# Three constant tables made on GpSimd and a coarser load of x in an eight-core decoder layer

## Chip, cores and metric

One Trainium2 chip, all 8 of its cores. Each core runs the same program on its own 128 of the 1024 tokens; nothing is exchanged between cores. The metric is the device time of the slowest core in microseconds (us).

## What is computed

One decoder layer with two token mixers that run from one input projection, and a layer norm at the end. Cut to what matters here:

```python
mod = silu(c) @ w_ada + b_ada                     # 2048 x 6144 weights, one vector c
shift, scale, gate = split(mod, 3)
u = x * (1 + scale) + shift                       # x: 1024 x 2048
h = u @ w_in                                      # 2048 x 8704
y_pool = pool_mixer(p_in, w_grp, pool_scale) * silu(p_gate)   # trailing means over 2, 4, 8, 16 tokens, minus the token
y_attn = sliding_window_attention(q, k, v, sinks) * silu(a_gate)   # window 128, blocks of 128, softmax with a sink
merged = sigmoid(g_pool) * (y_pool @ w_pool_up) + sigmoid(g_attn) * (y_attn @ w_attn_up)
out = layernorm(2 ** 0.25 * x + gate * (merged @ w_out), ln_g, ln_b)
```

Everything is float32.

## The kernel before

**The stream.** Each core needs all the weights. They are laid out as one stream of loads of 1 MB (128 partitions, rows of 8 KB) into `raw`, a ring of eight slots (`RAW = 8`). SyncE (SP) issues them in a fixed order, `STREAM`; load n goes to slot n % 8 and waits at L320 until load n - 8 has been used: a load of `w_ada` (called mod below) when VectorE has reduced it (`mod_made`), any other (called w) when TensorE has multiplied with it (`w_used`). The stream begins mod 0, mod 1, w 0, mod 2, mod 3, w 1, and so on, so load 8 waits for mod 0, load 9 for mod 1 and load 10 for w 0. A wait of SP holds back all loads behind it.

**The first stage** (16 steps k). VectorE reduces two mod loads into columns (L482), scales and shifts x into `u_full` (L522, in place over `x_in`), and TensorE multiplies w k with it in float32 (L781 to L786). After every fourth step there are two further loads of weights (L793). Ahead of step 0 TensorE spreads columns to rows by matmuls with the identity `ident` (L743): first `c_act` (the activated c, from which ScalarE copies `c2`, which L482 needs), then 40 of `columns_sb` (pooling scale, ln_g, ln_b). Only then it turns the first chunk of x (L738, `x_turned`), and VectorE waits for that at L522.

**The later stages.** Each load is split by ScalarE (L344) and VectorE (L505) into a high and a low part, and TensorE does three products with them (L726, L727, L731). Between these lie scores (masked in L555 on VectorE, which reads `mask`), softmax, pooling (L848 and L849 on TensorE, which read `band` and `band_halo`), the gates, and at the end the layer norm on VectorE.

**The small tensors.** At the start SP loads the columns and the identity, 64 KB; ScalarE's queue loads x in four parts of 512 KB (rows of 4 KB, of a tensor whose rows are 16 KB apart), then `consts` (416 KB: the pooling band, its halo part, the mask) and the sinks:

```python
            sp.dma_start(columns_sb[:], cols_in).then_inc(cols_landed, 16)          # L302
            sp.dma_start(ident[:], identity).then_inc(ident_landed, 16)             # L303
            act.dma_start(x_chunk[:, 0:4], xt[:, 0:4]).then_inc(x_landed[0], 16)    # L331
            act.dma_start(cst, consts).then_inc(cst_landed, 16)                     # L334
```

GpSimd does nothing in the kernel before.

Of the kernel before, what the change touches and what calls it, by code (L numbers as in the profile page):

```python
# [37 lines left out]
PW = 1024  # L38
# [6 lines left out]
WINDOW = 128  # L45
# [8 lines left out]
MASKED = -1e30  # L54
# [55 lines left out]
HALO = max(POOL_WINDOWS)  # L110
# [1 line left out]
AT_Z = (68, 70)  # L112


def hybrid_layer(nc, xt, cols_in, identity, consts, sinks, w_stream, w_grp, out):
    with ExitStack() as ctx:
        def sb(name, shape, dt=F32):
            return ctx.enter_context(nc.sbuf_tensor(name, shape, dt))
# [1 line left out]
        def sem(name):  # L120
            return ctx.enter_context(nc.semaphore(name))
# [8 lines left out]
        with nc.sbuf_tensor("early", [P, PW + 6 * P + 4 * HALO], F32) as early:  # L130
            pass
        y_t = sb("y_t", [P, 2, NK, T], F32R)
        x_in = sb("x_in", [P, NK * 2 * T])
# [3 lines left out]
        ident = sb("ident", [P, P])  # L137
# [17 lines left out]
        band_halo = cst[:, 6 * P:]  # L155
# [31 lines left out]

        landed = [sem(f"landed{n}") for n in range(RAW)]
        cols_landed = sem("cols_landed")
        x_landed = [sem(f"x_landed{n}") for n in range(4)]  # L190
# [5 lines left out]
        ident_landed = sem("ident_landed")  # L196
        c_spread = sem("c_spread")
        c2_made = sem("c2_made")
        pscale_spread = sem("pscale_spread")
# [98 lines left out]
        block = ctx.enter_context(nc.Block())  # L298

        @block.sync  # L300
        def _(sp):
            sp.dma_start(columns_sb[:], cols_in).then_inc(cols_landed, 16)  # L302
            sp.dma_start(ident[:], identity).then_inc(ident_landed, 16)  # L303
            for n, tile in enumerate(STREAM):
                if n >= RAW:

                    last = STREAM[n - RAW]
                    sp.wait_ge(mod_made if last[0] == "mod" else w_used, last[1] + 1)
                if tile == ("w", NW - 1):
                    sp.dma_start(raw[:, n % RAW, 0:FRONT], w_stream[:, n, 0:FRONT]).then_inc(landed[n % RAW], 16)  # L310
                elif tile == ("mod", 3 * NK - 1):
                    for i in range(LAST_PARTS):
                        sp.dma_start(raw[:, n % RAW, part_cols(i)], w_stream[:, n, part_cols(i)]
                                     ).then_inc(part_landed[i], 16)
                    w = SLOT_OF["w", NW - 1]
                    for h in range(2):
                        sp.dma_start(raw[:, w % RAW, half_cols(h)], w_stream[:, w, half_cols(h)]
                                     ).then_inc(half_landed[h], 16)
                else:
                    sp.dma_start(raw[:, n % RAW], w_stream[:, n]).then_inc(landed[n % RAW], 16)  # L320
                if tile == ("w", N1 + 8):
# [5 lines left out]
            sp.wait_ge(stored, 64)  # L327

        @block.scalar
        def _(act):  # L330
            act.dma_start(x_chunk[:, 0:4], xt[:, 0:4]).then_inc(x_landed[0], 16)  # L331
            for n in range(1, 4):
                act.dma_start(x_chunk[:, 4 * n:4 * n + 4], xt[:, 4 * n:4 * n + 4]).then_inc(x_landed[n], 16)
            act.dma_start(cst, consts).then_inc(cst_landed, 16)  # L334
            act.dma_start(sink[:], sinks[0].partition_broadcast(P)).then_inc(sink_landed, 16)

            def split_w(m):
# [21 lines left out]
            for k in range(NK):  # L359

                if k < 4:
                    act.wait_ge(x_turned, k + 1)
                    nc.scalar.copy(z[:, k * NB:(k + 1) * NB], ps[:, 7]).then_inc(x_copied, 1)
                act.wait_ge(u_made, k + 1)
                nc.scalar.copy(u_own[:, 0, k], u_full[:, k, T:]).then_inc(u_hi, 1)  # L365

            def evacuate():

# [101 lines left out]
        def _(dve):  # L470
# [42 lines left out]
            for k in range(NK):  # L513

                mod_column(2 * k)
                if k:
                    split_u(k - 1)
                mod_column(2 * k + 1)
                dve.wait_ge(x_landed[k // 4], 16)
# [27 lines left out]
            def maxima(kh):  # L547

                dve.wait_ge(scores_done, kh + 1)
                dve.wait_ge(cst_landed, 16)  # L550
                dve.wait_ge(sink_landed, 16)
                wait(dve, probs_turned, kh - 1)
                for j, (kvh, g) in enumerate(heads_of(kh)):
                    h = kvh * QG + g
                    ins = nc.vector.tensor_tensor_reduce(  # L555
                        out=prob[:, kh % 2, j], in0=ps[:, 4 + j // 2, j % 2 * 2 * T:(j % 2 + 1) * 2 * T], in1=mask,
                        scale=HD ** -0.5, scalar=sink[:, h:h + 1], op0=ALU.add, op1=ALU.max,
                        accum_out=negmax[:, h:h + 1])
# [157 lines left out]
            for n in range(4):  # L716
                cols = slice(n * NB, (n + 1) * NB)
# [5 lines left out]
        def _(pe):  # L723
# [19 lines left out]
                return nc.tensor.matmul(ps[:, bank, at * P:(at + 1) * P], column.broadcast_to([P, P]), ident[:],  # L743
                                        start=True, stop=True)

            pe.wait_ge(ident_landed, 16)
            pe.wait_ge(c_made, 1)
            for n in range(4):
                for j in range(4):
# [18 lines left out]
            for m, (stage, chunk, k) in enumerate(WEIGHTS[:N1]):  # L768
                if stage == "first" and k < 4:

                    pe.wait_ge(x_landed[k], 16)
# [228 lines left out]
def shape_constants(core):  # L1000


    t = np.arange(T)
    source = np.arange(-T, T)[:, None]
    band = np.zeros((2 * T, len(POOL_WINDOWS), T), np.float32)
# [4 lines left out]
    rel = T + t[:, None] - np.arange(2 * T)  # L1010
    seen = (rel >= 0) & (rel < WINDOW) & (np.arange(2 * T) + (core - 1) * T >= 0)
    mask = np.where(seen, 0.0, MASKED)
    halo = np.eye(4, dtype=np.float32)[:, None, :, None] * band[T - 32:T, :, :HALO]
    return np.concatenate([band[T:].reshape(T, -1), mask, halo.reshape(T, -1)], axis=1).astype(np.float32)


# [53 lines left out]
```

## Time and profile before

| | us |
|---|---|
| median of 3 runs | 493.35 (493.2 to 493.94) |
| the profiled execution | 493.63 |
| its span on the slowest core (core 0) | 491.8 |
| spans of the eight cores | 487.6 to 491.8 |
| TensorE busy | 415.3 (84%) |
| VectorE busy | 333.4 (68%) |
| ScalarE busy | 188.5 (38%) |
| GpSimd busy | 0.2 |
| moved by DMA | 160.21 MB |

The span runs from the first to the last instruction of a core. The execution's own time is 1.8 us more than the longest span. Busy times say how long an engine had work, not which of them the others waited for.

### The profile page before, as it was taken

The page shows a single profiled execution, that of the slowest core. Times are in us where ns is not written, and L with a number is a line of the kernel's source. Part 1 is how long each engine was busy: PE and PEld are TensorE (multiplying, and loading weights), DVE is VectorE, ACT ScalarE, POOL GpSimd, SP SyncE. Part 2 cuts the span into 40 slices and gives each one's busy share as a digit, 9 for nine tenths or more (in the row PEclk, how much of TensorE's full clock was granted, in tenths as well). Part 3 has the DMA queues.
Part 4 walks back from the last instruction along what each step waited for, and adds up shares of the span by engine and source line. Part 5 has one row for each costly group of instructions (what it writes and reads, how often), then busy time and mean ns, then how long its engine had stood idle before and what let it go on. Part 6 is the DMA issues. An engine that isn't in the chain of part 4 may idle for free.

```text
span 491.8 us, 4279 instructions; the slowest of 8 cores (487.6 to 491.8 us)
## 1 busy us (share of the span) xinstructions
PE 415.3 (84%) x1676; PEld 287.9 (59%) x1676; DVE 333.4 (68%) x321; ACT 188.5 (38%) x193; POOL 0.2 (0%) x4
## 2 busy tenths in 40 slices
PE   3887876778687479876999999999999999999870
PEld 3832322333232234654777889888888888887760
DVE  0456265444626641975988899779875899988965
ACT  2600000000000004553676665544856666766400
POOL 0000000000000000000000000000000000000000
PEclk9988898898798979998888888888888889999986
DMA  8999999999999999999999999999999999999953
GB/s 225 309 350 346 340 343 342 336 344 334 336 345 338 344 332 350 337 323 346 341 342 340 344 336 330 334 343 338 344 342 336 338 326 333 348 344 346 341 174 85
DMA packets 23635, 160.21 MB, mean 326 GB/s; under 512 B 2880, under 2 KB 3008, under 8 KB 4800
## 3 DMA queue, kind: packets, MB, share of 16 engines
q1 hardware_dynamic: 22752, 157.42, 93.8%
q10 hardware_dynamic: 864, 2.53, 2.0%
q8 instruction: 13, 0.21, 0.2%
q14 instruction: 6, 0.05, 0.0%
HBM read 158.89 MB, written 1.05 MB: 325 GB/s over the span
## 4 chain that ended last, share of the span: by engine, by line
PE 45%; DMA 38%; DVE 10%; ACT 3%; SPq 2%; issue 1%; DVEq 0%; ACTq 0%
DMA raw<-w_stream 38%; PE ps L731 10%; PE ps L726 10%; PE ps L727 10%; PE ps L781 5%; DVE lo L505 4%; PE ps L793 3%; DVE raw L482 3%; ACT hi L344 2%; SPq L320 1%; PE ps L837 1%; PE ps L738 1%; DVE arena L555 1%; PE ps L783 1%; PE ps L861 1%
## 5 line engine op out<-in xcount | busy, mean ns | idle before, releaser
L505 DVE TENSOR_TENSOR lo<-raw,hi 128x2048 fp32r<-128x2048 f32 x74 | 168.8, 2288 | 51.2 <-ACT hi L344 51.2
L344 ACT CAST hi<-raw 128x2048 fp32r<-128x2048 f32 x74 | 140.9, 1907 | 94.1 <-DMA raw<-w_stream 69.5
L482 DVE CUSTOM_DVE_ANT_0 raw<-raw,c,columns_sb 128x2048 f32<-128x2048 f32 x47 | 110.3, 2347 | 85.8 <-DMA raw<-w_stream 79.5
L781 PE MATMUL ps<-raw,x_in 128*128 128x512 f32 x128 | 76.7, 756 | 41.5 <-DMA raw<-w_stream 31.8
L726 PE MATMUL ps<-hi,u_own 128*128 128x512 f32 (+1 forms) x240 | 100.4, 421 | 7.5 <-ACT hi L344 7.4
L727 PE MATMUL ps<-hi,u_own 128*128 128x512 f32 (+1 forms) x240 | 97.7, 410 | 0.0
L781 PEld LDWEIGHTS ps<-raw,x_in 128*128 128x128 f32 x128 | 29.4, 240 | 82.9 <-DMA raw<-w_stream 49.2
L731 PE MATMUL ps<-lo,u_own 128*128 128x512 f32 (+1 forms) x240 | 68.7, 412 | 2.7 <-DVE lo L505 2.6
L726 PEld LDWEIGHTS ps<-hi,u_own 128*128 128x128 f32 x240 | 49.5, 206 | 19.9 <-ACT hi L344 8.4
L731 PEld LDWEIGHTS ps<-lo,u_own 128*128 128x128 f32 x240 | 47.3, 205 | 16.2 <-DVE lo L505 7.6
L727 PEld LDWEIGHTS ps<-hi,u_own 128*128 128x128 f32 x240 | 49.7, 207 | 9.1 <-issue 0.2
L365 ACT CAST u_own<-x_in 128x128 fp32r<-128x128 f32 x16 | 4.8, 298 | 130.2 <-DVE x_in L522 130.2
L793 PE MATMUL ps<-raw,x_in 128*128 128x512 f32 x64 | 28.5, 599 | 0.0
L726 PE MATMUL ps<-hi,y_t 128*128 128x512 f32 x64 | 26.8, 419 | 0.0
L727 PE MATMUL ps<-hi,y_t 128*128 128x512 f32 x64 | 26.4, 413 | 0.0
L793 PEld LDWEIGHTS ps<-raw,x_in 128*128 128x128 f32 x64 | 11.8, 190 | 15.0 <-issue 15.0
L731 PE MATMUL ps<-lo,y_t 128*128 128x512 f32 x64 | 18.3, 411 | 0.0
L783 PE MATMUL ps<-raw,x_in 128*128 128x512 f32 x32 | 16.3, 592 | 0.0
L726 PEld LDWEIGHTS ps<-hi,y_t 128*128 128x128 f32 x64 | 13.1, 205 | 2.6
L727 PEld LDWEIGHTS ps<-hi,y_t 128*128 128x128 f32 x64 | 13.1, 205 | 2.5
L731 PEld LDWEIGHTS ps<-lo,y_t 128*128 128x128 f32 x64 | 13.0, 203 | 2.7
L402 ACT ACTIVATE arena<-arena,small 128x256 f32<-128x256 f32 x16 | 8.0, 498 | 10.6 <-DVE small L563 10.6
(99 smaller groups left out, 257.0 us busy)
## 6 DMA issues: line engine op xcount, KB each, us to landing
raw<-w_stream SPq DMA_DIRECT2D x146, 1024.0 KB, 17.8
x_in<-xt ACTq DMA_DIRECT2D x4, 512.0 KB, 10.2
raw<-w_stream SPq DMA_DIRECT2D x3, 512.0 KB, 17.2
arena<-w_grp SPq DMA_DIRECT2D x1, 1024.0 KB, 19.5
out<-z SPq DMA_DIRECT2D x4, 256.0 KB, 3.8
raw<-w_stream SPq DMA_DIRECT2D x2, 256.0 KB, 17.5
early<-consts ACTq DMA_DIRECT2D x1, 416.0 KB, 21.9
ident<-identity SPq DMA_DIRECT2D x1, 64.0 KB, 5.4
```

What stands on the lines that cost most here:

```text
L320: sp.dma_start(raw[:, n % RAW], w_stream[:, n]).then_inc(landed[n % RAW], 16)
L344: nc.scalar.copy(hi[:, m % HI], raw[:, slot(("w", m))]).then_inc(w_hi, 1)
L402: nc.scalar.activation(prob[:, kh % 2, j], prob[:, kh % 2, j], ACT.Exp, bias=negmax[:, h:h + 1], accum_out=den[:, h:h + 1])
L482: nc.vector.tensor_tensor_reduce(out=tile, in0=tile, in1=c2[:], scale=0.5, scalar=bias[:, n:n + 1], op0=ALU.mult, op1=ALU.add, accum_out=m ...
L505: nc.vector.tensor_tensor(lo[:, s], raw[:, s], hi[:, m % HI].bitcast(F32), ALU.subtract).then_inc(w_lo, 1)
L555: ins = nc.vector.tensor_tensor_reduce(out=prob[:, kh % 2, j], in0=ps[:, 4 + j // 2, j % 2 * 2 * T:(j % 2 + 1) * 2 * T], in1=mask, scale=H ...
L726: nc.tensor.matmul(bank, a_hi, w_hi_part, start=first, stop=False)
L727: nc.tensor.matmul(bank, a_lo, w_hi_part, start=False, stop=False)
L731: return nc.tensor.matmul(bank, a_hi, w_lo_part, start=False, stop=last)
L781: nc.tensor.matmul(ps[:, bank], u_full[:, k, T:], raw[:, s, n * NB:(n + 1) * NB], start=k == 0, stop=k == NK - 1)
L783: nc.tensor.matmul(ps[:, 1], u_full[:, k, 0:T], raw[:, s, 0:NB], start=k == 0, stop=k == NK - 1)
L793: ins = nc.tensor.matmul(ps[:, bank], u_full[:, KT * k + kk, T:], raw[:, s, kk * NB:(kk + 1) * NB], start=KT * k + kk == 0, stop=KT * k + ...
```

## The change

The identity, the attention mask and the pooling band are made by GpSimd with MEMSET and AFFINE_SELECT. `consts` keeps what differs between cores: the halo part of the band, its first 16 columns (`band_head`), and one column `prev_mask`, 129 floats per partition in place of 832. GpSimd copies `band_head` over the band when it has landed; ScalarE adds `prev_mask` to the half of the mask that stands for the previous block. x is stored as two parts and loaded in two loads of 1 MB with rows of 8 KB.

```diff
-            sp.dma_start(ident[:], identity).then_inc(ident_landed, 16)
...
+        @block.gpsimd
+        def _(pool):
+            nc.gpsimd.memset(ident[:], 0.0).then_inc(ident_zeroed, 1)
+            pool.wait_ge(ident_zeroed, 1)
+            nc.gpsimd.affine_select(ident[:], ident[:], [[1, P]], ALU.not_equal, 1.0, base=0, channel_multiplier=-1
+                                    ).then_inc(ident_made, 1)
+            nc.gpsimd.memset(mask, 0.0).then_inc(mask_zeroed, 1)
+            pool.wait_ge(mask_zeroed, 1)
+            nc.gpsimd.affine_select(mask[:, 0:P], mask[:, 0:P], [[1, P]], ALU.is_ge, MASKED, base=-1,
+                                    channel_multiplier=-1).then_inc(mask_cut, 1)
+            nc.gpsimd.affine_select(mask[:, P:], mask[:, P:], [[-1, P]], ALU.is_ge, MASKED, base=0,
+                                    channel_multiplier=1).then_inc(mask_made, 1)
+            for g, w in enumerate(POOL_WINDOWS):
+                nc.gpsimd.memset(band[:, g], 1.0 / w).then_inc(band_filled, 1)
...
+            pool.wait_ge(cst_landed, 16)
+            pool.wait_ge(band_made, 4)
+            nc.gpsimd.tensor_copy(band[:, :, 0:HALO], band_head).then_inc(band_made, 1)
...
-            act.dma_start(x_chunk[:, 0:4], xt[:, 0:4]).then_inc(x_landed[0], 16)
-            for n in range(1, 4):
-                act.dma_start(x_chunk[:, 4 * n:4 * n + 4], xt[:, 4 * n:4 * n + 4]).then_inc(x_landed[n], 16)
-            act.dma_start(cst, consts).then_inc(cst_landed, 16)
+            for n in range(2):
+                act.dma_start(x_chunk[:, 8 * n:8 * n + 8], xt[n]).then_inc(x_landed[n], 16)
+            act.dma_start(core_consts, consts).then_inc(cst_landed, 16)
...
+            act.wait_ge(cst_landed, 16)
+            act.wait_ge(mask_cut, 1)
+            nc.scalar.activation(mask[:, 0:P], mask[:, 0:P], ACT.Identity, bias=prev_mask).then_inc(mask_made, 1)
...
-                dve.wait_ge(cst_landed, 16)
+                dve.wait_ge(mask_made, 2)
...
-            pe.wait_ge(ident_landed, 16)
+            pe.wait_ge(ident_made, 1)
...
                 pe.wait_ge(cst_landed, 16)
+                pe.wait_ge(band_made, 5)
```

On SP, at the start of the program, the rows before are these (columns, identity, then the stream; the last rows are the end of the stream):

```order
L302 DMA columns_sb<-cols 128x104
L303 DMA ident<-identity 128x128
L320 DMA raw<-w_stream 128x2048 x67
L322 DMA arena<-w_grp 128x2048
L320 DMA raw<-w_stream 128x2048 x79
```

and now:

```order
L312 DMA columns_sb<-cols 128x104
L329 DMA raw<-w_stream 128x2048 x67
L331 DMA arena<-w_grp 128x2048
L329 DMA raw<-w_stream 128x2048 x79
L319 DMA raw<-w_stream 128x1024
```

One load is gone, and the stream stands right behind the columns; its loads are the same. On ScalarE, at the start, the rows before are:

```order
L331 DMA x_in<-xt 128x1024
L333 DMA x_in<-xt 128x1024 x3
L334 DMA early<-consts 128x832
L335 DMA sink<-sinks 128x16
L347 ACT_TABLE_LOAD
L347 ACTIVATE c_act<-columns_sb 128x16
```

and now:

```order
L377 DMA x_in<-xt 128x2048 x2
L378 DMA early<-consts 128x129
L379 DMA sink<-sinks 128x16
L391 ACT_TABLE_LOAD
L391 ACTIVATE c_act<-columns_sb 128x16
```

Two DMAs fewer stand ahead of the table load and of `c_act`. GpSimd's rows in the changed kernel, from the start of its block (`early` is the tensor that holds the mask and the band):

```order
L342 MEMSET ident 128x128
L344 ISA
L344 AFFINE_SELECT ident<-ident 128x128
L348 MEMSET early 128x256
L350 AFFINE_SELECT early<-early 128x128
L352 AFFINE_SELECT early<-early 128x128
L357 MEMSET early 128x128 x4
L360 AFFINE_SELECT early<-early 128x128 x4
L364 AFFINE_SELECT early<-early 128x128 x4
L368 AFFINE_SELECT early<-early 128x128 x4
L372 COPY early<-early 128x4x16
```

All of these are new. Ahead of the first AFFINE_SELECT the build has put an instruction of its own, shown as ISA, which stands between the MEMSET and the identity.

## Rows read from the trace of the kernel before

**Rows 1.** The page: DMA share and GB/s in 40 slices, and the queues.

```profile
DMA  8999999999999999999999999999999999999953
GB/s 225 309 350 346 340 343 342 336 344 334 336 345 338 344 332 350 337 323 346 341 342 340 344 336 330 334 343 338 344 342 336 338 326 333 348 344 346 341 174 85
...
q1 hardware_dynamic: 22752, 157.42, 93.8%
q10 hardware_dynamic: 864, 2.53, 2.0%
```

**Rows 2.** Windows of core 0: length, busy by engine, TensorE clock, DMA share, GB/s.

```profile
4.00:8.00 4.00, 0.31 (x1) 0.34 (x2) 0.26 (x2) 1.50 (x2) 0.00 (x0) 1.00 0.96 179
100.00:200.00 100.00, 76.31 (x215) 31.88 (x214) 48.21 (x53) 10.44 (x16) 0.00 (x0) 0.90 0.99 340
260.00:400.00 140.00, 139.79 (x606) 118.13 (x605) 115.51 (x92) 86.56 (x81) 0.00 (x0) 0.81 0.99 338
400.00:460.00 60.00, 59.36 (x261) 47.54 (x260) 54.90 (x39) 39.59 (x25) 0.00 (x0) 0.99 0.99 340
```

**Rows 3.** Landing times of the stream's loads issued between 320 and 340 us.

```profile
DMA to landing us min/median/max: 9.6/11.5/13.8
```

**Rows 4.** Chain that ended last, near its end (start, us, what).

```profile
457.62 17.43 DMA raw<-w_stream
475.09 1.85 PE ps L990 x4
```

**Rows 5.** The page: DMA issues (count, KB each, median us to landing).

```profile
x_in<-xt ACTq DMA_DIRECT2D x4, 512.0 KB, 10.2
...
early<-consts ACTq DMA_DIRECT2D x1, 416.0 KB, 21.9
ident<-identity SPq DMA_DIRECT2D x1, 64.0 KB, 5.4
```

**Rows 6.** Timeline of core 0, first 30 us (start, us).

```profile
0.34 0.10 POOL L1063 MEMSET const-uint8-127<- 128x1 uint8 x1
...
5.82 1.28 ACT L347 ACT_TABLE_LOAD   x1 [5.82 <-issue]
...
7.69 5.46 PE L743 MATMUL ps<-ident,c_act 128*128 128x128 f32 x32 [7.69 <-DVE c_act L472]
...
13.80 2.35 DVE L482 CUSTOM_DVE_ANT_0 raw<-raw,c,columns_sb 128x2048 f32<-128x2048 f32 x1 [6.18 <-ACT c L350]
...
19.48 2.35 DVE L482 CUSTOM_DVE_ANT_0 raw<-raw,c,columns_sb 128x2048 f32<-128x2048 f32 x1 [3.32 <-DMA raw<-w_stream]
...
22.80 0.63 PE L738 MATMUL ps<-ident,x_in 128*128 128x128 f32 x4 [0.72 <-issue]
...
24.38 5.40 PE L781 MATMUL ps<-raw,x_in 128*128 128x512 f32 x8 [0.95 <-DMA raw<-w_stream]
```

**Rows 7.** The same of core 1: its first matmuls.

```profile
8.13 1.22 PE L743 MATMUL ps<-ident,c_act 128*128 128x128 f32 x4 [8.13 <-DMA ident<-identity]
```

**Rows 8.** Stream loads of core 0 issued from 20 to 30 us.

```profile
L320 SPq DMA_DIRECT2D raw<-w_stream x1: 328/328/328, 21.9 to 21.9; - x1
...
DMA to landing us min/median/max: 23.1/23.1/23.1
```

**Rows 9.** Stream loads of core 0 issued from 30 to 40 us.

```profile
L320 SPq DMA_DIRECT2D raw<-w_stream x5: 328/452/605, 31.3 to 38.6; - x5
```

**Rows 10.** Instructions that read `early` (ns min/median/max, first and last start).

```profile
L555 DVE CUSTOM_DVE_ANT_0 arena<-ps,early,sink x16: 475/478/480, 234.7 to 276.2; 128x256 f32<-128x256 f32 x16
L848 PE MATMUL ps<-early,arena x16: 301/308/401, 302.4 to 306.2; 128*128 128x128 f32 x16
```

**Rows 11.** ScalarE's timeline at the end of the first stage (start, us).

```profile
180.56 0.30 ACT L365 CAST u_own<-x_in 128x128 fp32r<-128x128 f32 x1 [9.28 <-DVE x_in L522]
190.01 1.90 ACT L344 CAST hi<-raw 128x2048 fp32r<-128x2048 f32 x1 [9.16 <-DMA raw<-w_stream]
```

**Rows 12.** Window of core 4, columns as in rows 2.

```profile
22.00:28.00 6.00, 4.65 (x14) 2.24 (x14) 0.41 (x1) 1.39 (x3) 0.00 (x0) 1.00 0.69 231
```

More of the change, by code:

```diff
@@ L112, with hybrid_layer @@
 AT_Z = (68, 70)
-def hybrid_layer(nc, xt, cols_in, identity, consts, sinks, w_stream, w_grp, out):
+def hybrid_layer(nc, xt, cols_in, consts, sinks, w_stream, w_grp, out):
     with ExitStack() as ctx:
@@ L129, in hybrid_layer @@
         m_t = u_own
-        with nc.sbuf_tensor("early", [P, PW + 6 * P + 4 * HALO], F32) as early:
+        with nc.sbuf_tensor("early", [P, PW + 6 * P + 8 * HALO + 1], F32) as early:
             pass
@@ L154, in hybrid_layer @@
         mask = cst[:, 4 * P:6 * P]
-        band_halo = cst[:, 6 * P:]
+        core_consts = cst[:, 6 * P:]
+        band_halo = core_consts[:, 0:4 * HALO]
+        band_head = core_consts[:, 4 * HALO:8 * HALO].rearrange("p (g t) -> p g t", g=4)
+        prev_mask = core_consts[:, 8 * HALO:8 * HALO + 1]
         c_col, bias, g_col, b_col = (columns_sb[:, a * NK:b * NK] for a, b in ((0, 1), (1, 4), (4, 5), (5, 6)))
@@ L189, in hybrid_layer @@
         cols_landed = sem("cols_landed")
-        x_landed = [sem(f"x_landed{n}") for n in range(4)]
+        x_landed = [sem(f"x_landed{n}") for n in range(2)]
         cst_landed = sem("cst_landed")
@@ L195, in hybrid_layer @@
         part_landed = [sem(f"part_landed{n}") for n in range(LAST_PARTS)]
-        ident_landed = sem("ident_landed")
+        ident_zeroed = sem("ident_zeroed")
+        ident_made = sem("ident_made")
+        mask_zeroed = sem("mask_zeroed")
+        mask_cut = sem("mask_cut")
+        mask_made = sem("mask_made")
+        band_filled = sem("band_filled")
+        band_cut = sem("band_cut")
+        band_made = sem("band_made")
         c_spread = sem("c_spread")
@@ L327, in _ @@
             sp.wait_ge(stored, 64)
+        @block.gpsimd
[12 more added lines that the diff above has]
+                nc.gpsimd.memset(band[:, g], 1.0 / w).then_inc(band_filled, 1)
+            for g, w in enumerate(POOL_WINDOWS):
+                pool.wait_ge(band_filled, g + 1)
+                nc.gpsimd.affine_select(band[:, g], band[:, g], [[1, P]], ALU.is_ge, 0.0, base=0,
+                                        channel_multiplier=-1).then_inc(band_cut, 1)
+            for g, w in enumerate(POOL_WINDOWS):
+                pool.wait_ge(band_cut, g + 1)
+                nc.gpsimd.affine_select(band[:, g], band[:, g], [[-1, P]], ALU.is_ge, 0.0, base=w - 1,
+                                        channel_multiplier=1).then_inc(band_cut, 1)
+            for g, w in enumerate(POOL_WINDOWS):
+                pool.wait_ge(band_cut, g + 5)
+                nc.gpsimd.affine_select(band[:, g], band[:, g], [[1, P]], ALU.not_equal, 1.0 / w - 1.0, base=0,
+                                        channel_multiplier=-1).then_inc(band_made, 1)
+            pool.wait_ge(cst_landed, 16)
+            pool.wait_ge(band_made, 4)
+            nc.gpsimd.tensor_copy(band[:, :, 0:HALO], band_head).then_inc(band_made, 1)
@@ L518, in _ @@
                 mod_column(2 * k + 1)
-                dve.wait_ge(x_landed[k // 4], 16)
+                dve.wait_ge(x_landed[k // 8], 16)
                 dve.wait_ge(x_turned, k // 4 + 1)
@@ L769, in _ @@
                 if stage == "first" and k < 4:
-                    pe.wait_ge(x_landed[k], 16)
+                    pe.wait_ge(x_landed[k // 2], 16)
                     wait(pe, x_copied, k)
@@ L1000, in shape_constants @@
 def shape_constants(core):
-    t = np.arange(T)
-    source = np.arange(-T, T)[:, None]
-    band = np.zeros((2 * T, len(POOL_WINDOWS), T), np.float32)
+    t = np.arange(HALO)
+    source = np.arange(-32, T)[:, None]
+    band = np.zeros((32 + T, len(POOL_WINDOWS), HALO), np.float32)
     for g, w in enumerate(POOL_WINDOWS):
@@ L1009, in shape_constants @@
         band[:, g] = np.where(inside, 1.0 / count, 0.0) - (source == t)
[L1010 to L1014, printed above, removed]
+    halo = np.eye(4, dtype=np.float32)[:, None, :, None] * band[0:32]
+    prev_mask = np.full((T, 1), 0.0 if core else MASKED)
+    return np.concatenate([halo.reshape(T, -1), band[32:].reshape(T, -1), prev_mask], axis=1).astype(np.float32)
 def kernel(x, c, w_ada, b_ada, w_in, w_pool_grp, pool_scale, sinks, w_pool_up, w_attn_up, w_out, ln_g, ln_b):
@@ L1051 @@
     w_g = flat(np.asarray(w_pool_grp)[0].reshape(4, 2, P, 2 * P).transpose(2, 0, 1, 3))
-    shared = {"cols": cols, "identity": np.eye(P, dtype=np.float32), "sinks": flat(sinks),
+    shared = {"cols": cols, "sinks": flat(sinks),
               "w_stream": w_stream, "w_grp": w_g}
@@ L1059 @@
         halo = x[(core - 1) * T:core * T] if core else np.zeros((T, D), np.float32)
-        x_t = np.concatenate([halo, own]).T.reshape(NK, P, 2 * T).transpose(1, 0, 2)
+        x_t = np.concatenate([halo, own]).T.reshape(2, NK // 2, P, 2 * T).transpose(0, 2, 1, 3)
         per_core.append({"xt": flat(x_t), "consts": shape_constants(core)} | shared)
@@ L1064 @@
     tensors = {name: nc.dram_tensor(name, a.shape, F32, kind="ExternalInput").ap() for name, a in per_core[0].items()}
-    names = ("xt", "cols", "identity", "consts", "sinks", "w_stream", "w_grp")
+    names = ("xt", "cols", "consts", "sinks", "w_stream", "w_grp")
     out = nc.dram_tensor("out", [T, D], F32, kind="ExternalOutput").ap()
```

## The prediction

> **What bounds the kernel now.** The busy shares point at TensorE (84%), but the page's DMA line is the one to start with: 9 in every slice from the second to the last but two, at 323 to 350 GB/s from the third slice to the third from last [rows 1]. The windows say the same in three stages that look quite different on the engines. From 100 to 200 us TensorE is busy 76 of 100 us, from 260 to 400 us 139.79 of 140 us at 0.81 of its clock, from 400 to 460 us 59.36 of 60 us at 0.99; and the DMA engines carry 340, 338 and 340 GB/s at a share of 0.99 in all three [rows 2]. An engine that became the limit would leave its slots unreleased and the DMA engines dry. That nearly shows at one place: loads issued between 320 and 340 us land after 9.6 us at the least [rows 3]. A load of 1.05 MB takes 3.1 us of the stream at 340 GB/s, so about three loads were still in flight then, never none. The chain that ended last confirms the end: the last loads are issued at 457.6 us and land 17.43 us later, and only then comes the tail, from 475.09 us on [rows 4]. So the span is: start, 157 MB of stream and some 2.5 MB of small tensors at the stream's rate, then a fixed tail of 16.7 us. A byte less anywhere moves the end, whoever is on the chain at that moment.
>
> The rate: queue 1 moved 157.42 MB in packets that took 93.8% of 491.8 us, which is 461.3 us, so 341 GB/s [rows 1].
>
> **The change, part by part.**
>
> *Bytes.* The identity was 64 KB, which is 65,536 B [rows 5]. `consts` goes from 128 x 832 floats (425,984 B, the 416 KB of rows 5) to 128 x 129 floats (66,048 B). Together 425,472 B less per core, and at 341 GB/s that is 1.25 us. All of it lies in the first 25 us, but as nothing is dry later, the whole stream moves forward: -1.25 us.
>
> *The shape of the start.* From 4 to 8 us the core moved 179 GB/s at a share of 0.96 [rows 2]. Against 341 GB/s that is 4 x 162 = 648 KB missing, or 1.9 us. In this stretch the x loads with 4 KB rows and the identity with its 512-byte rows are what there is to move; the stream's load 0 is queued on SP behind both small tensors. Queue 10 as a whole (x, consts, sinks) took 2.0% of 491.8 us, 9.8 us, for 2.53 MB, where 341 GB/s would need 7.4 us [rows 1]. The change takes the identity out from ahead of the stream, and moves the same x in half the packets. How much comes back no row shows: at the least nothing (the slow stretch could be something that all cores meet while they start, and larger x rows can also hold up the columns, each of whose small rows shares its engine with one x row), at the most the 1.9 us. I take 0.5 us, a quarter: nearer to nothing, as the rows do not say that packet size or queue order is what makes it slow. -0.5 us, between 0 and -1.9.
>
> *Issue time.* ScalarE issues two DMAs fewer ahead of its table load at 5.82 us, and SP one fewer ahead of the stream. Both only make `c_act` and the stream's first load earlier; the former leads to the next point, the latter is in the 0.5 us.
>
> *The identity on GpSimd.* TensorE's first matmul waited for VectorE's `c_act` on core 0, at 7.69 us [rows 6], and for the identity's landing on core 1, at 8.13 us [rows 7]. Now it waits for a MEMSET, the extra instruction and an AFFINE_SELECT. The trace holds only MEMSETs of one column, 0.10 us; the nearest rows to the extra instruction are ScalarE's table load, 1.28 us [rows 6], and, as a bound far off, a transfer that queues among the others, as consts did with 21.9 us [rows 5]. So the identity stands at about 2 us at the best and 23 us at the worst.
>
> What hides it: from the first matmul to the turned x it takes 22.80 + 0.63 - 7.69 = 15.7 us [rows 6], and this chain holds back VectorE's L522 and with it w 0, which TensorE uses from 24.38 us and whose slot lets load 10 be issued at 31.3 us [rows 6, 9]. But load 9 was issued at 21.9 us and lands 23.1 us later, at 45.0 us [rows 8]. The DMA engines thus have work until about 45.0 - 1.25 = 43.8 us, and load 10 may be issued up to 12.5 us later than it was, which puts the limit for the identity at 7.7 + 12.5, some 20 us (loads 8 and 9 wait for mod 0 and mod 1 only, which VectorE reduces from 13.80 and 19.48 us [rows 6], and load 8 is needed only at about 38 us). I take 0 us. In the first stage TensorE has 24% idle time [rows 2] in which it catches up.
>
> The Trainium skill, GPSIMD Engine Reference, section 2.1 (Instruction dispatch), says that the first call to a freshly loaded GpSimd kernel also pays a load of its code of about 6 us with no visible instruction. No row of this trace can show it, since GpSimd runs only four MEMSETs. By that figure the identity would be there at about 7 to 8 us, where it landed before, and the estimate of the sum would stay the same.
>
> *Mask and band.* 16 further instructions on GpSimd. The nearest rows for one of 128x128 are a cast on ScalarE, 0.30 us [rows 11], from below 0.10 us [rows 6], and from above the 1.90 us of a 128x2048 cast [rows 11]: 2 to 30 us in all. The mask is first read at 234.7 us and the band at 302.4 us [rows 10]. 0 us. ScalarE's new step on the mask, 0.3 us, stands behind the cast at 180.56 us, ahead of 9.16 us of idle time [rows 11]; its inputs are 150 us old. 0 us.
>
> **The sum**, against the profiled execution of 493.63 us: -1.25 - 0.5 = -1.75, so 491.9 us. That execution was 0.28 us above the median of the runs, 493.35 us; from the median I get **491.6 us**. A difference under 0.2%, or 1.0 us, is about what a measurement of this kernel can't tell from none.
>
> **Rivals.**
>
> *The start gives back all of it.* Then -1.25 - 1.9 = -3.15, 490.2 us. For it: the cores end 4.2 us apart with the same bytes, and on core 4 the share falls to 0.69 at 231 GB/s from 22 to 28 us [rows 12], which at 341 GB/s is another 1.9 us. So the slowest cores lose their time in the first 30 us, and a smoother start may help just them. Against it: no row ties that dip to the small tensors.
> The Trainium skill, DMA: Bandwidth & Descriptors, section Rules for kernel authors, asks for 1 MiB or more per DMA for the best rate; x now meets that and did not before, which speaks for this rival, as do the 9.8 us of queue 10.
>
> *The saved time does not reach the end.* From 260 to 400 us TensorE is the tighter one: if it is the real bound and its clock rises from 0.81 only when it did before, an earlier start there ends in more time at the low clock. With 140 us of full TensorE an advance of 1.25 us can be eaten up, leaving 0 to -0.8 us: 493.0 us. Against it: the DMA engines were never dry there [rows 2, 3]. The same time results if larger x rows delay the columns and the first stream loads by as much as the bytes give.
>
> *GpSimd is late (slower than before).* If the extra instruction takes as long as the consts transfer, 21.9 us [rows 5], the identity is there at about 23.5 us, 15.8 us later than the first matmul of rows 6, and load 10 goes out at 31.3 + 15.8 = 47.1 us, 3.3 us after the DMA engines went dry at 43.8 us. Nothing later gives that back: 493.35 - 1.75 + 3.3 = 494.9 us, and up to 2 us more until data flow again (the first slice needs about that long [rows 1]). Each us beyond 20 costs one; it has eaten the gain at 22 us and is measurably slower from 23 us, or from 21 us with the 2 us. For it: the code has to come from somewhere while the stream runs. Against it: it needs over ten times what ScalarE's table load took (1.28 us [rows 6]).
>
> **Chances.** The forecast 0.50; the full start 0.14; the saving lost on the way 0.24; GpSimd late 0.12. The likeliest time is 491.6 us. The unknown costs run from 490.2 to 494.9 us; leaving out the late GpSimd, the range is 489.9 (a little under the full start, as cores differ) to 494.2 us; the forecast's own range is 490.9 to 492.3. Faster by over 0.2% (below 492.36): nearly all of the first (0.46) and the second (0.14), 0.60. Within 0.2%: the third and the rest of the first, 0.27. Slower (above 494.3): 0.13, the fourth and a little for the start.
>
> **What the changed profile should show.** Queue 10 at about 2.17 MB and total DMA 159.8 MB. The second slice at 315 GB/s or more on the slow cores. The last landing near 473.3 us and the tail still 16.7 us. The first matmul at 6 to 9 us, waiting for ScalarE and VectorE or for GpSimd. No VectorE wait at L555's successor or TensorE wait at pooling for GpSimd. Loads in flight around 330 us still about three. I am wrong if the share of the DMA engines falls below 0.95 anywhere between 30 and 460 us, or if the first matmul comes later than 20 us, or if 1.25 us less at 100 us is no longer there at 475 us.

## The result and the profile after

| | before | changed |
|---|---|---|
| median, 24 runs each | 493.24 us (492.05 to 497.81) | 491.83 us (491.14 to 492.99) |
| ratio changed / before | | 0.9967 [0.9955, 0.998] |
| profiled execution | 493.63 us | 491.72 us |
| its span on the slowest core | 491.8 us (core 0) | 490.0 us (core 5) |
| spans of the cores | 487.6 to 491.8 us | 484.9 to 490.0 us |

The change saves 1.4 us by the medians, 1.6 us by the ratio: a third of a percent, but the interval of the ratio leaves 1 out. 491.6 us had been predicted, as the likeliest time.

The page of the changed kernel, lines as in [rows 1], and those of its DMA issues that answer to [rows 5]:

```profile
DMA  8899999999999999999999999999999999999963
GB/s 250 277 346 346 340 346 344 316 332 342 342 341 350 342 341 316 345 338 342 345 341 340 333 330 351 333 347 334 336 348 328 340 344 346 333 338 344 329 219 86
DMA packets 23203, 159.78 MB, mean 326 GB/s; under 512 B 2832, under 2 KB 2960, under 8 KB 4112
...
q1 hardware_dynamic: 22608, 157.35, 94.4%
q10 hardware_dynamic: 576, 2.17, 1.4%
...
x_in<-xt ACTq DMA_DIRECT2D x2, 1024.0 KB, 9.9
...
early<-consts ACTq DMA_DIRECT2D x1, 64.5 KB, 16.8
```

The bytes went as intended: 160.21 to 159.78 MB in all, queue 10 from 2.53 to 2.17 MB. Queue 10 needed 1.4% of 490.0 us, 6.9 us, where it needed 9.8 us.

Windows of core 0, columns as in [rows 2]:

```profile
4.00:8.00 4.00, 2.09 (x10) 2.12 (x11) 0.46 (x2) 0.56 (x3) 1.99 (x9) 1.00 1.00 282
100.00:200.00 100.00, 78.08 (x213) 32.82 (x212) 48.16 (x53) 10.73 (x17) 0.00 (x0) 0.86 0.99 340
260.00:400.00 140.00, 139.79 (x605) 118.00 (x604) 115.60 (x92) 86.66 (x81) 0.00 (x0) 0.81 0.99 339
400.00:460.00 60.00, 59.39 (x259) 46.72 (x258) 54.67 (x39) 39.45 (x25) 0.00 (x0) 1.00 1.00 340
```

From 260 to 400 us this core shows what it showed before, to the hundredth: TensorE busy 139.79 of 140 us at 0.81 (1.2 GHz for a part of the time), and yet 339 GB/s at a share of 0.99. Core 5 has the same rate with TensorE at 0.99:

```profile
260.00:400.00 140.00, 129.15 (x613) 102.40 (x612) 117.07 (x93) 87.27 (x81) 0.00 (x0) 0.99 0.99 339
```

So in this stage neither the clock nor TensorE sets the pace. On all eight cores the share from 30 to 460 us is 0.99, at 339 or 340 GB/s. (The DMA share is the part of the time in which the DMA engines are busy with a packet; the rate is what they move in it.)

The timeline of the slowest core, core 5, first 27 us (start, duration, instruction, the idle time before it and what ended it), answering to [rows 6]:

```profile
0.81 0.20 POOL L342 MEMSET ident<- 128x128 f32 x1 [0.29 <-POOLq L1109]
...
1.24 0.29 POOL L344 TENSOR_SCALAR_AFFINE_SELECT ident<-ident 128x128 f32<-128x128 f32 x1 [0.23 <-POOL ident L342]
...
3.08 1.28 ACT L391 ACT_TABLE_LOAD   x1 [3.08 <-issue]
...
4.96 1.02 POOL L368 TENSOR_SCALAR_AFFINE_SELECT early<-early 128x128 f32<-128x128 f32 x4
5.58 0.22 ACT L391 ACTIVATE c_act<-columns_sb 128x16 f32<-128x16 f32 x1 [1.22 <-DMA columns_sb<-cols]
...
6.16 5.54 PE L790 MATMUL ps<-ident,c_act 128*128 128x128 f32 x32 [6.16 <-DVE c_act L519]
...
18.55 2.23 POOL L372 COPY early<-early 128x64 f32<-128x64 f32 x1 [12.57 <-DMA early<-consts]
...
21.35 0.63 PE L785 MATMUL ps<-ident,x_in 128*128 128x128 f32 x4 [0.72 <-issue]
...
23.02 5.40 PE L828 MATMUL ps<-raw,x_in 128*128 128x512 f32 x8 [1.04 <-DMA raw<-w_stream]
```

The identity is ready at 1.53 us and all of GpSimd's tables at 6.0 us. TensorE's first matmul now waits on all cores for `c_act`, that is for ScalarE, which waits for the columns. It starts between 5.91 and 7.74 us, by core. The latest is core 4, where ScalarE sat idle until the columns landed:

```profile
7.17 0.22 ACT L391 ACTIVATE c_act<-columns_sb 128x16 f32<-128x16 f32 x1 [2.48 <-DMA columns_sb<-cols]
...
7.74 4.60 PE L790 MATMUL ps<-ident,c_act 128*128 128x128 f32 x20 [7.74 <-DVE c_act L519]
```

The readers of the tables stand where they stood ([rows 10]):

```profile
L602 DVE CUSTOM_DVE_ANT_0 arena<-ps,early,sink x16: 476/479/481, 234.5 to 276.0; 128x256 f32<-128x256 f32 x16
L896 PE MATMUL ps<-early,arena x16: 272/275/356, 300.3 to 303.5; 128*128 128x128 f32 x16
```

The chain that ended last, around the last landing, answering to [rows 4]:

```profile
456.80 17.85 DMA raw<-w_stream
...
474.69 1.15 PE ps L1038 x4
```

Where the time was won shows in the landings of the stream's loads (load n, mean over the eight cores, us from the span's start):

| n | 0 | 1 | 2 | 3 | 7 | 12 | 30 | 60 | 90 | 120 | 145 |
|---|---|---|---|---|---|---|---|---|---|---|---|
| before | 13.9 | 18.7 | 23.5 | 27.0 | 39.2 | 54.3 | 110.3 | 203.0 | 299.4 | 392.8 | 470.1 |
| changed | 14.6 | 18.8 | 22.9 | 26.0 | 38.0 | 53.1 | 109.1 | 201.8 | 298.0 | 391.3 | 468.8 |

The first load comes 0.6 us later. The coarser x loads do that: with the tables made on GpSimd and x in four loads it lands at 12.0 us (e1 below), with x in two loads on the same chip at 15.1 us (e3). From load 7, at 39 us, the stream is 1.2 us ahead, and it keeps 1.1 to 1.5 us to the end. This holds for the mean only. Single cores end between 1.9 us behind and 3.9 us ahead of where they were. On cores 0 and 1, whose TensorE clock is at 0.81 from 260 to 400 us in both profiles, the mean lead is 1.8 us at load 75 (251 us), 1.0 us at load 120 (391 us) and 1.3 us at load 145.

### The profile page after: what moved, and what is told of

The parts are those of the page before. It is cut to its first block, busy times and chain, and to the rows that moved or that the text cites. A ratio compares the mean times of both kernels' runs of the same rounds, so it can differ in the third digit from the quotient of the medians.

```text
span 490.0 us, 4311 instructions; the slowest of 8 cores (484.9 to 490.0 us)
## 1 busy us (share of the span) xinstructions
PE 403.6 (82%) x1676; PEld 268.0 (55%) x1676; DVE 334.2 (68%) x321; ACT 188.7 (39%) x194; POOL 7.2 (1%) x26
## 2 busy tenths in 40 slices
DMA packets 23203, 159.78 MB, mean 326 GB/s; under 512 B 2832, under 2 KB 2960, under 8 KB 4112
## 3 DMA queue, kind: packets, MB, share of 16 engines
q10 hardware_dynamic: 576, 2.17, 1.4%
## 4 chain that ended last, share of the span: by engine, by line
DMA 49%; PE 25%; DVE 15%; ACT 5%; issue 3%; SPq 1%; DVEq 0%; ACTq 0%
DMA raw<-w_stream 49%; DVE lo L552 6%; PE ps L828 5%; PE ps L778 5%; PE ps L773 4%; PE ps L774 4%; ACT hi L388 4%; DVE raw L529 4%; PE ps L840 3%; ACT arena L449 1%; DVE arena L602 1%; PE ps L830 1%; SPq L329 1%; PE ps L909 1%; PE ps L833 1%
## 5 line engine op out<-in xcount | busy, mean ns | idle before, releaser
L529 DVE CUSTOM_DVE_ANT_0 raw<-raw,c,columns_sb 128x2048 f32<-128x2048 f32 x47 | 110.4, 2348 | 88.2 <-DMA raw<-w_stream 88.2
L828 PE MATMUL ps<-raw,x_in 128*128 128x512 f32 x128 | 77.0, 757 | 42.5 <-DMA raw<-w_stream 26.8
L773 PE MATMUL ps<-hi,u_own 128*128 128x512 f32 (+1 forms) x240 | 95.8, 402 | 11.6 <-ACT hi L388 11.4
L774 PE MATMUL ps<-hi,u_own 128*128 128x512 f32 (+1 forms) x240 | 93.0, 390 | 0.0
L778 PE MATMUL ps<-lo,u_own 128*128 128x512 f32 (+1 forms) x240 | 67.0, 403 | 5.1 <-DVE lo L552 4.8
L773 PEld LDWEIGHTS ps<-hi,u_own 128*128 128x128 f32 x240 | 45.8, 191 | 25.1 <-ACT hi L388 10.9
L778 PEld LDWEIGHTS ps<-lo,u_own 128*128 128x128 f32 x240 | 43.3, 193 | 22.7 <-DVE lo L552 14.5
L774 PEld LDWEIGHTS ps<-hi,u_own 128*128 128x128 f32 x240 | 46.0, 192 | 8.7 <-issue 0.2
L773 PE MATMUL ps<-hi,y_t 128*128 128x512 f32 x64 | 26.1, 407 | 2.0 <-ACT hi L388 1.9
L774 PE MATMUL ps<-hi,y_t 128*128 128x512 f32 x64 | 25.5, 398 | 0.0
L773 PEld LDWEIGHTS ps<-hi,y_t 128*128 128x128 f32 x64 | 12.3, 192 | 5.6 <-ACT hi L388 2.6
L778 PEld LDWEIGHTS ps<-lo,y_t 128*128 128x128 f32 x64 | 12.1, 196 | 4.7 <-DVE lo L552 2.3
L774 PEld LDWEIGHTS ps<-hi,y_t 128*128 128x128 f32 x64 | 12.3, 193 | 2.4
```

Source lines behind the costliest of these rows:

```text
L529: nc.vector.tensor_tensor_reduce(out=tile, in0=tile, in1=c2[:], scale=0.5, scalar=bias[:, n:n + 1], op0=ALU.mult, op1=ALU.add, accum_out=m ...
L773: nc.tensor.matmul(bank, a_hi, w_hi_part, start=first, stop=False)
L774: nc.tensor.matmul(bank, a_lo, w_hi_part, start=False, stop=False)
L778: return nc.tensor.matmul(bank, a_hi, w_lo_part, start=False, stop=last)
L828: nc.tensor.matmul(ps[:, bank], u_full[:, k, T:], raw[:, s, n * NB:(n + 1) * NB], start=k == 0, stop=k == NK - 1)
```

## The experiments

Eleven runs of nine new kernels, on three chips whose times differ by 1% (the kernel before: 499.21 us for e1 to e4, 499.24 us for c1, e4b, e5 and e6, 494.90 us for e7, e9 and e10). So each is told as its ratio to the kernel before on its own chip; each us of it is the difference of the two medians there.

### The two parts apart

`e1_tables_only`, the changed kernel with x in four loads as before:

```diff
-            for n in range(2):
-                act.dma_start(x_chunk[:, 8 * n:8 * n + 8], xt[n]).then_inc(x_landed[n], 16)
+            for n in range(4):
+                act.dma_start(x_chunk[:, 4 * n:4 * n + 4], xt[:, 4 * n:4 * n + 4]).then_inc(x_landed[n], 16)
```

> The changed kernel, but x comes in four loads with rows of 4 KB as before. If the gain is the 425,472 bytes that are no longer loaded, this keeps it: 1.25 us at 341 GB/s, so 0.3% under the kernel before. If the coarser load of x carries it, most of the gain is gone: less than 0.5 us under the kernel before.

Measured: 498.01 us, 0.9981 [0.9969, 0.9994], 1.2 us faster by the medians, 0.95 us by the ratio.

`e2_x_only`, the kernel before with the opposite edit (two x loads with 8 KB rows), tables loaded:

> The kernel before, with x in two loads with rows of 8 KB as its only edit; identity and tables are loaded. Same bytes. If bytes alone count: no change (within 0.5 us). If the start's shape counts: 0.5 us faster by the prediction's middle value, 1.9 us at the most. From 4 to 8 us it should move more than 179 GB/s on core 0 in either case; the question is whether that reaches the end.

Measured: 498.93 us, 0.9993 [0.998, 1.0007], 0.3 us faster, not to be told from none. From 4 to 8 us the eight cores carry 176 to 285 GB/s before, 189 to 241 in e1, 223 to 288 in e2 and 243 to 297 changed; their means are 227, 212, 252 and 274. The first and the last are from another chip than e1 and e2; the changed kernel itself has a mean of 242 in c1, and e3, which starts as it does, 244. Only the x edit lifts this stretch. On one chip, between e1 and e3, it is 32 GB/s x 4 us = 128 KB, or 0.4 us; between before and e2, on two chips, 25 x 4 = 100 KB, or 0.3 us.

### Is it the bytes, wherever they lie?

`e3_bytes_late`, the changed kernel with a load of the 425,472 B that were saved, put into the middle of the stream (issued at 354.4 us); nothing reads it:

```diff
+                if tile == ("w", N1 + 44):
+                    sp.dma_start(arena[:, 0:EXTRA], extra).then_inc(extra_landed, 16)
```

> The changed kernel with one more load, of 425,472 bytes, in the middle of the stream (nothing reads it). If the span is the bytes of the stream at its rate, wherever they lie, it loses all that the tables gained: 1.25 us over the changed kernel. If the gain comes from the first 25 us only (a queue less crowded, a first matmul earlier) or TensorE is the bound where this load lies, the time is that of the changed kernel.

Measured: 499.19 us, 0.9997 [0.9982, 1.0011]. Its DMA issue and its total on the page:

```profile
DMA packets 23347, 160.21 MB, mean 322 GB/s; under 512 B 2848, under 2 KB 2976, under 8 KB 4256
...
arena<-extra SPq DMA_DIRECT2D x1, 415.5 KB, 20.8
```

The same bytes, moved in the busiest stage for TensorE, take back the whole gain (1.1 us against the changed kernel by the ratios of c1, 1.5 us by that of the first 24 runs; the changed kernel was not run on this chip). The landings show the step where it was put in. Against e1, on the same chip, load 90 lands 0.4 us later and load 105 at the same time (0.1 us earlier), as means over the eight cores; load 120 lands 1.45 us later and load 145 1.6 us later. So the end is set by the sum of bytes, and the gain does not hang on the start being short. One limit: in the profile of e3 all cores have TensorE's clock at 0.98 or more from 260 to 400 us. For cores at 0.81 the evidence is their 339 GB/s and the lead of cores 0 and 1 above.

### How much slack does the identity have?

`c1_changed_again` is the changed kernel itself on the second chip. `e5_ident_9us_late` and `e6_ident_19us_late` put one or two long MEMSETs ahead of the identity on GpSimd:

```diff
+            for i in range(2):      # e6; range(1) in e5
+                nc.gpsimd.memset(arena[:, 0:10752], 0.0).then_inc(delayed, 1)
+                pool.wait_ge(delayed, i + 1)
```

> The changed kernel itself once more, beside the others on one chip. If the gain holds on another chip it is again 0.3% under the kernel before, 1.0 to 2.2 us. Part of it by addition: tables only and x only gave 0.19% and 0.07%, so 0.26% if they add up.

> The changed kernel with a MEMSET of 10,752 columns on GpSimd ahead of the identity, about 9 us, so that the first matmul starts near 11 us instead of 6 to 7.7 us. By the prediction's slack (an identity up to 20 us late is hidden by loads 8 and 9) the time is that of the changed kernel. If the start of TensorE counts: 3 to 5 us slower.

> As the one before with two such MEMSETs, so the identity stands near 20 us, at the edge that the prediction gave. By the slack: the same time as the changed kernel, within 1 us, and the DMA engines just about dry when load 10 is issued, near 43 us. If the start of TensorE counts: 13 us slower.

Measured: c1 497.78 us, 0.9975 [0.9956, 0.9993]; e5 497.68 us, 0.9959 [0.9946, 0.9972]; e6 500.12 us, 1.0011 [0.999, 1.0032]. An identity at 10.7 us costs nothing that can be measured. One at 19.8 us costs 2.3 us against c1 by the medians (1.8 us by the ratios), where less than 1 us had been expected. Core 3 of e6, its slowest; first the timeline, then the windows:

```profile
0.81 18.17 POOL L344 MEMSET arena<- 128x10752 f32 x2 [0.29 <-POOLq L1113]
...
19.81 6.58 PE L794 MATMUL ps<-ident,c_act 128*128 128x128 f32 x32 [19.81 <-POOL ident L348]
```

```profile
36.00:40.00 4.00, 3.29 (x11) 1.68 (x12) 3.22 (x5) 0.81 (x2) 0.00 (x0) 1.00 0.99 336
40.00:44.00 4.00, 4.00 (x19) 1.75 (x18) 3.86 (x4) 0.72 (x2) 0.00 (x0) 0.89 0.38 143
...
40.00:41.00 1.00, 1.00 (x4) 0.52 (x3) 1.00 (x1) 0.00 (x0) 0.00 (x0) 1.00 0.93 328
41.00:42.00 1.00, 1.00 (x7) 0.20 (x9) 0.93 (x2) 0.00 (x0) 0.00 (x0) 0.93 0.49 205
42.00:43.00 1.00, 1.00 (x12) 0.51 (x5) 0.93 (x2) 0.00 (x0) 0.00 (x0) 0.81 0.08 33
43.00:44.00 1.00, 1.00 (x4) 0.52 (x3) 1.00 (x1) 0.72 (x2) 0.00 (x0) 0.81 0.02 8
44.00:45.00 1.00, 1.00 (x3) 0.45 (x2) 1.00 (x4) 0.06 (x1) 0.00 (x0) 0.81 0.40 106
...
44.00:48.00 4.00, 4.00 (x9) 1.56 (x7) 3.86 (x7) 0.06 (x1) 0.00 (x0) 0.81 0.83 254
48.00:60.00 12.00, 12.00 (x43) 5.11 (x43) 5.03 (x6) 1.57 (x4) 0.00 (x0) 0.81 0.99 300
```

The queue's rows for this core show why the engines run dry (loads issued before 20 us, from 20 to 36 us, from 42.5 to 46 us):

```profile
L330 SPq DMA_DIRECT2D raw<-w_stream x8: 415/472/782, 1.2 to 5.2; - x8
...
L330 SPq DMA_DIRECT2D raw<-w_stream x2: 328/328/328, 29.4 to 31.7; - x2
...
L330 SPq DMA_DIRECT2D raw<-w_stream x3: 328/427/429, 42.6 to 43.5; - x3
```

This is the late-GpSimd rival, made to happen. Loads 8 and 9 are issued only at 29.4 and 31.7 us, as VectorE's first reductions need `c`, which is spread with the identity; then SP waits for w 0, and load 10 goes out at 42.6 us. Loads 8 and 9 still land at 41.3 and 43.7 us, no later than on core 3 of the changed kernel (41.8 and 45.1 us). While both are in flight the engines stay busy (0.93 from 40 to 41 us). With load 9 alone the share falls to 0.49, then to 0.08 and 0.02, and load 10 brings it back only from 44 us on. The other core of the pair, core 2, moves more in just that stretch:

```profile
42.00:44.00 2.00, 2.00 (x8) 1.09 (x7) 2.00 (x3) 0.78 (x2) 0.00 (x0) 0.81 1.02 393
```

The mean over the eight cores from 36 to 60 us is 308 GB/s, in c1 339: 31 GB/s x 24 us = 744 KB, or 2.2 us of stream, which is the 2.3 us that the run lost. Nothing later gives it back. The dry stretch itself is about half of that. The other half, 50 GB/s x 8 us = 400 KB, lies from 48 to 56 us, where all eight cores move only 279 to 308 GB/s (c1: 340 on average) at a share of 0.94 to 1.00; here is core 0, which did not run dry:

```profile
48.00:56.00 8.00, 8.00 (x34) 3.24 (x34) 5.06 (x6) 0.78 (x2) 0.00 (x0) 0.81 0.99 289
```

Why the packets take longer there is open. It shows that a share near 1 does not by itself mean the full rate.

### The half-idle stretch of the first 30 us

The dip of [rows 12] was open in the prediction. Changed, it is still there, earlier; of core 7, which has it, and of core 1, which has not:

```profile
18.00:24.00 6.00, 2.89 (x25) 2.49 (x23) 2.77 (x3) 2.85 (x6) 2.23 (x1) 0.91 0.73 224
```

```profile
18.00:24.00 6.00, 4.61 (x37) 3.97 (x36) 2.77 (x3) 3.60 (x7) 2.23 (x1) 1.00 1.00 341
```

Of the small loads, the sinks are the odd one: 64-byte rows, one for each of 128 partitions, broadcast from one row in memory. `e4_sinks_in_consts` (and `e4b_sinks_again`, the same on the second chip) gives `consts` 16 more columns with them:

```diff
-            act.dma_start(sink[:], sinks[0].partition_broadcast(P)).then_inc(sink_landed, 16)
+        sink = core_consts[:, 8 * HALO + 1:]
```

> The changed kernel, with the sinks as 16 more columns of the consts load in place of a load of their own with rows of 64 bytes. In both kernels half of the cores show a stretch of 2 to 6 us in which the DMA engines are partly idle (share down to 0.4 or below), just while the sinks' rows are moved. If these rows cause it: the stretch is gone on all cores and the time falls by 1 to 2 us under the changed kernel. If it is something else: same time and stretch.

> The kernel with the sinks inside the consts load once more, now beside the changed kernel. The partly idle stretch is gone on every core, but the two cores of a pair together moved only some 5% more in those 12 us than in the changed kernel, as one moved more while the other stalled. If what counts is the pair: 0.5 us under the changed kernel. If what counts is the slowest core: 1 us or more under it. If the stretch costs nothing: the same.

Measured: e4 497.44 us, 0.9964 [0.995, 0.9978]; e4b 497.06 us, 0.9959 [0.9944, 0.9973]. e4b is 0.7 us under c1, less than the 1 to 2 us first expected. Windows of core 2, first of c1, then of e4b:

```profile
12.00:24.00 12.00, 8.64 (x76) 8.24 (x74) 5.13 (x5) 6.50 (x12) 2.26 (x1) 0.95 0.83 264
```

```profile
12.00:24.00 12.00, 10.62 (x88) 9.78 (x87) 5.13 (x5) 7.24 (x13) 2.26 (x1) 1.00 0.98 327
```

Three more to see whether it holds in other surroundings: `e7_before_sinks` (the kernel before, with this edit alone), `e9_tables_sinks_x4` (e4 with x in four loads) and `e10_one_small_load` (columns, `consts` and sinks in one load with rows of 996 bytes, first on SP).

> The kernel before, with the sinks as 16 more columns of its consts load as the only edit. If the sinks' rows of 64 bytes cost the 0.7 us that their removal gave in the changed kernel, this is 0.5 to 0.8 us under the kernel before, and no core shows a stretch between 20 and 30 us with a share under 0.7.

> Tables on GpSimd and sinks inside consts, but x in four loads with rows of 4 KB. If the coarser load of x is worth its 0.35 us here too, this is 0.35 us over the same kernel with two loads, so 0.33% under the kernel before (that one was 0.36 to 0.41% under). If the coarser load is worth nothing by itself: the same 0.36 to 0.41%.

> The changed kernel with columns, consts and sinks in one small load, first on SP (128 rows of 996 bytes in place of three sets of rows of 416, 516 and 64 bytes). Same bytes. If small rows cost more than their bytes, each sharing its engine with one row of x or of the stream, another 0.2 to 0.5 us under the version with the sinks in consts, 0.45 to 0.5% under the kernel before. If the two remaining sets are harmless: the same 0.36 to 0.41%.

Measured: e7 494.44 us, 0.9993 [0.9984, 1.0003]; e9 493.39 us, 0.9982 [0.9965, 0.9998]; e10 493.04 us, 0.9962 [0.995, 0.9974]. e10, with five runs, gives no more than e4 did, so the small loads that were left cost nothing that shows. In windows of 2 us from 16 to 30 us, each core's lowest share is either at 0.84 or above, or between 0.42 and 0.79:

| kernel | sinks' own load | cores that fall to 0.79 or lower | when |
|---|---|---|---|
| before | yes | 1, 2, 4, 7 | 22 to 28 us |
| e1 | yes | 0, 3, 4, 6 | 26 to 30 us |
| e2 | yes | 1, 2, 4, 7 | 18 to 22 us |
| changed | yes | 0, 3, 5, 7 | 18 to 22 us |
| c1 | yes | 1, 2, 5, 6 | 18 to 24 us |
| e3 | yes | 0, 2, 4, 6 | 18 to 24 us |
| e5 | yes | 1, 3, 5, 7 | 18 to 24 us |
| e6 | yes | 0, 2, 4, 7 | 18 to 24 us |
| e4, e4b, e7, e9, e10 | no | none | |

Eight profiles with the load have the dip, and in each of them on exactly one core of each pair 0/1, 2/3, 4/5, 6/7, now the one, now the other. Five without it have none. So the load is what it takes, and the two cores of a pair share something. The dip's price is small: the sinks edit gave 0.35 us on the kernel before and 0.7 us on the changed one (e4b against c1), with overlapping intervals both times. Summed over all cores, the rates say the same: from 12 to 30 us the mean is 315 GB/s in c1 and 330 in e4b, 270 KB or 0.8 us. One reason for the small price shows in the windows from 12 to 24 us: in c1 core 1 moves 272 GB/s and its mate, core 0, 336, in e4b the two move 321 each. The mate takes up part of what is left, as core 2 did in e6.

## Why the prediction came out right, and what missed in it

**Bound by bytes: right.** The share is 0.99 at 340 GB/s in each stage on all cores, at either mix of TensorE's clock levels; e3 is the direct test, at the higher clock.

**Bytes, -1.25 us: right within the noise.** e1, which is this term with the four x loads, gives -0.95 by the ratio and -1.2 us by the medians, and e3 gives 1.5 us back in its landings. The landings of the changed kernel, 1.1 to 1.5 us ahead from 39 us on, hold this term and the next together, so they leave little for the next.

**Shape of the start, -0.5 us between 0 and -1.9: right as a choice, wrong in a sign to look for.** e2 measured -0.35 us; the changed kernel against e1 is -0.3 us by the ratios of c1, -0.7 us by that of the first 24 runs; e10 and e4 against e9 make it about -0.9 us. None of these is clear of the noise. The worth of it here is some half us, as an estimate from these, not the 1.9 us of the full-start rival. The Trainium skill, DMA: Bandwidth & Descriptors, Rules for kernel authors, asks for 1 MiB or more per DMA; the traces agree in sign at most. Queue 10 with the same bytes took 1.7 to 2.0% of the span before and 1.7 to 1.8% in e2, by core. Its fall from 9.8 to 6.9 us comes mostly with the tables: it is at 1.5% in e1 already, on the slowest core, with x in four loads. Missed: the second slice was to carry 315 GB/s or more, and core 5 had 277. The prediction did not know what the dip was; it moved from 22 us into this slice.

**The sum, -1.75 us: right**, against -1.4 by the medians and -1.6 by the ratio, a quarter us or so too much. The -0.5 us in it was a choice from a range of 1.9 us, so that the sum came out this close is in part luck.

**Identity on GpSimd at no cost: right.** Ready at 1.53 us, below the 2 us taken as the best. The instruction that the build puts ahead of AFFINE_SELECT shows as no more than 0.23 us between MEMSET and AFFINE_SELECT. The Trainium skill, GPSIMD Engine Reference, section 2.1, has a load of code of about 6 us on the first call; this trace does not show one between the two instructions. What happens ahead of the span's start no trace here shows.

**The slack of 20 us: wrong.** With the identity at 19.8 us the kernel had already lost 2.3 us. The limit lies between 10.7 and 19.8 us; if each us beyond it costs one, it is at 17.5 us, which is an estimate. Load 10 came when that step said (31.3 + 12.1 = 43.4 us against 42.6). What failed is the step from landings to work: it took the engines to be busy until load 9 lands and again from the issue of load 10. On core 3 of e6 they ran dry about 2 us before load 9 landed at 43.7 us, and moved next to nothing for over 1 us after load 10 was issued. The late rival had named "up to 2 us more until data flow again"; the slack left that out. The step also said that loads 8 and 9 wait for the reductions only and left out that these wait for `c`, and so for the identity. They were issued 11 and 9 us later for it than in c1 (29.0 and 31.3 us against 17.7 and 21.9, as means), yet landed no later (41.8 and 44.3 us against 42.0 and 45.0). So nothing here says that this omission cost the time.

**Mask and band at no cost: right.** 16 instructions, done by 6.0 us, and 2.23 us of COPY at 18.55 us, against a first reader at 234.5 us.

**The columns:** named only as a reason for a small gain in the shape term. It took place: the columns land at 5.3 to 7.2 us, before at 4.4 to 6.0, and in e2, with the x edit alone, at 5.2 to 7.7 us. The first stream load lands 0.6 us later. Neither shows in the time: in e5 load 8 is issued 2.3 us and load 10 3.0 us later than in c1, at no cost.

**The tail, to stay 16.7 us: wrong, 15.3 us.** It ran from the last landing of the chain at 474.65 us (not 473.3) to 490.0 us. The chain's next steps behind the last landing, of before and then of changed:

```profile
476.94 0.85 PE ps L743 x4
477.79 1.43 PE ps L990 x4
...
479.34 0.43 DVE arena L638
```

```profile
475.96 0.43 DVE arena L685
```

Before, TensorE still had the products of a second piece to do behind those of [rows 4], and VectorE went on at 479.34 us; on core 5 now it had that behind it and VectorE went on after the first MATMULs, at 475.96 us. In this pair of profiles the two misses cancel: the landing on the chain came 0.4 us earlier (475.05 to 474.65 us), not 1.75, and the tail was 1.4 us shorter. That is luck of which core came last. The forecast rests on the mean: over the eight cores the very last load of the stream lands at 476.1 us before and 474.6 us changed, 1.5 us earlier, with a tail behind it of 13.0 to 16.1 us before and 13.0 to 14.7 us changed. The 16.7 us were no constant of the kernel.

**Loads in flight near 330 us, three: right on cores 0 and 1, where TensorE's clock is at 0.81.** On the six others, at 0.96 or more, the median landing takes 17.5 us or more, in both kernels: five to six loads. Landing times of the loads issued from 320 to 340 us, changed on core 0 (before 9.6/11.5/13.8, [rows 3]), changed on core 5, before on core 5:

```profile
DMA to landing us min/median/max: 9.4/11.8/14.1
```

```profile
DMA to landing us min/median/max: 15.0/18.3/21.0
```

```profile
DMA to landing us min/median/max: 14.2/18.5/21.6
```

**The rivals.** The lost saving is out: it needed a stage where TensorE decides, e3 shows bytes deciding in just that stage, and the lead of cores 0 and 1, at the low clock, is 1.3 us at the end of the stream. The full start is out for size. The late GpSimd is a real mechanism with the price it was given (2 to 3 us near its edge), but the identity, at 1.53 us, is at least 9 us away from that edge and 16 us by the estimate above.

**Left open:** whether it is the 64-byte rows, the broadcast from one row, or a further load on that queue, whatever its rows, that makes the sinks' load stall the engines; why one core of each pair is spared; why all cores move less from 48 to 56 us in e6; and whether e4 or e10 is faster than the changed kernel (0.9959 to 0.9964 against 0.9967 and 0.9975, all intervals overlapping).

## What to carry to other kernels

Where the DMA share is 0.99, and the rate the same, in stages with quite different engine loads, price an edit by its bytes at the stream's rate, wherever in the program they lie. Look for the saving in landing times as a mean over all cores, where it shows long before the end; a single core can be 2 us off either way. Look at the rate beside the share: e6 has 289 GB/s at 0.99. Tables that an index pattern can make cost GpSimd 0.2 to 0.3 us per 128x128 instruction here, and were free, as the first was ready at 1.5 us and first read at 5.9 us. For the slack of a producer, delay it on purpose by two known amounts: that gives both sides of the edge. And count the slack to the moment when the queue has no more packets to start, which was 2 us before the last landing here.

## What the hardware showed beside that

- GpSimd: MEMSET of 128x128 in 0.20 us, of 128x10752 in 9.1 us; AFFINE_SELECT of 128x128 in 0.29 us; a COPY of 128x64 in 0.24 us (e6 and e10, all cores).
- The same COPY took 2.23 us in the changed kernel (2.23 to 2.27 on its eight cores), where VectorE's L529, 2.35 us long, ran over all but its last 0.1 us. The other way round, in e5 and e6 VectorE's TENSOR_SCALAR of 128x16 (L525), which takes 0.16 to 0.33 us in the changed kernel, took 3.4 to 5.2 us and ended at 9.9 us on all eight cores, just as GpSimd's MEMSET of 9.1 us did; the SCALAR_TENSOR_TENSOR right before it (L523) took its 0.18 us in the middle of that MEMSET. So some instructions of the two engines hold each other up until the other's has ended. Nothing waited for these.
- A load of only 8 KB with 64-byte rows goes with a fall of the DMA share to between 0.42 and 0.79 over 2 us, on one core of each pair, while 1 MB loads are queued behind it; without it no core falls.
- Two 1 MB loads in flight kept the engines busy (0.93 from 40 to 41 us on core 3 of e6, with landings at 41.3 and 43.7 us); one did not (0.49 from 41 to 42 us, then next to nothing until 44 us).
- When one core of a pair runs dry the other moves more: 20 GB/s on core 3 and 393 on core 2 from 42 to 44 us in e6, 70 on core 1 and 406 on core 0.
